# Moving eight of the first layer's twelve modulation blocks in between the projections

## The edit

Of the first layer's twelve blocks four (shift and scale) stay ahead of the norm. The other eight are put into the ring one behind each of the first eight projection weight slots. Such a block is multiplied after the slot's third job and turned after its fifth; it uses PSUM banks 6 and 7 and the end of `regA` instead of banks 0 and 1 and the end of `yT`. Each of the eight is copied to `modraw` by itself. VectorE makes `modv` in two parts, the second after the delta-net's convolution. The second layer's modulation stays as it was.

```diff
+MOD_HEAD = 2 * D // SLOTW
+
+def mod_beside(L, g, s):
+    c = MOD_HEAD + [(g2, s2) for g2 in ("ret", "hg", "at", "gd") for s2 in range(len(GROUP_SLOTS[g2]))].index((g, s))
+    return c if L == 0 and c < MOD_ITEMS else None
...
             if L == 0:
-                self.modulation(0)
+                self.modulation(0, 0, MOD_HEAD)
             for g in ("ret", "hg", "at", "gd"):
                 for s, (c0, w) in enumerate(GROUP_SLOTS[g]):
                     self.item(L, g, s)
-                    for j in proj_jobs(L, c0, w):
+                    c = mod_beside(L, g, s)
+                    if c:
+                        self.item(L, "ada", c)
+                    for at, j in enumerate(proj_jobs(L, c0, w)):
                         self.job(L, g, s, j)
...
+                        if c and at == 2:
+                            self.job(L, "ada", c)
+                            self.free(L, "ada", c)
                     self.free(L, g, s)
...
-        MODP = yT[:, 7, TOK - SLOTW:TOK]
+        def mod_home(L, c):
+            return (regA[:, 7168:7680], 6) if L == 0 and c >= MOD_HEAD else (yT[:, 7, TOK - SLOTW:TOK], 0)
...
         def mod_pe(pe, L):
             pe.wait_ge(sem("vecs_ready"), 5)
-            for c in range(MOD_ITEMS):
+            for c in range(MOD_HEAD):
                 mod_mm(pe, L, c)
                 if c:
                     mod_turn(pe, L, c - 1)
-            mod_turn(pe, L, MOD_ITEMS - 1)
+            mod_turn(pe, L, MOD_HEAD - 1)
...
-        def mod_keep(act, L):
-            act.wait_ge(sem("mod_turned"), MOD_ITEMS * (L + 1))
+        def mod_keep(act, L, first, end):
+            act.wait_ge(sem("mod_turned"), MOD_ITEMS * L + end)
             if L:
-                act.wait_ge(sem("mod_ready"), L)
-            nc.scalar.activation(modraw[:, :], ps(1, 96), ACT.Copy).then_inc(sem("mod_raw"), 1)
+                act.wait_ge(sem("mod_ready"), L + 1)
+            cols = slice(8 * first, 8 * end)
+            return nc.scalar.activation(modraw[:, cols], psum[:, mod_home(L, first)[1] + 1, cols], ACT.Copy)
...
                     ins.then_inc(sem("jobs_done"), 1)
+                    if c and at == 2:
+                        mod_mm(pe, L, c)
+                    elif c and at == 4:
+                        mod_turn(pe, L, c)
...
                     nc.scalar.activation(dst, src, ACT.Copy).then_inc(sem("proj_evac"), 1)
+                    if c and at == 2:
+                        mod_evac(act, L, c)
+                    elif c and at == 4:
+                        ins = mod_keep(act, L, c, c + 1)
+                        if c == MOD_ITEMS - 1:
+                            ins.then_inc(sem("mod_raw"), 1)
...
             nc.vector.memset(stat[:, 60:61], 0.0).then_inc(sem("gd_conv"), 1)
+            if L == 0:
+                mod_dve(dve, L, MOD_HEAD, MOD_ITEMS)
```

More of the change, by code:

```diff
@@ L182, in __init__ @@
             if L + 1 < DEPTH:
-                self.modulation(L + 1)
+                self.modulation(L + 1, 0, MOD_ITEMS)
             self.item(L, "gdwork")
@@ L199, in __init__, with modulation @@
             self.experts.append(len(self.items))
-    def modulation(self, L):
-        for c in range(MOD_ITEMS):
+    def modulation(self, L, first, end):
+        for c in range(first, end):
             self.item(L, "ada", c)
@@ L554, in mod_mm @@
                 g = 32 * (k % 4)
-                ins = nc.tensor.matmul(psum[g:g + 32, 0, :], csil[:, k, :], w[:, k, :], start=(k < 4), stop=(k >= 4))
+                ins = nc.tensor.matmul(psum[g:g + 32, mod_home(L, c)[1], :], csil[:, k, :], w[:, k, :], start=(k < 4), stop=(k >= 4))
             ins.then_inc(sem("jobs_done"), 1)
@@ L562, in mod_turn @@
                 o = 2 * (4 * c + f)
-                ins = nc.tensor.matmul(psum[:, 1, o:o + 2], MODP[:, P * f:P * f + P], tab("sel")[:, 0:2], start=True, stop=True)
+                rows, bank = mod_home(L, c)
+                ins = nc.tensor.matmul(psum[:, bank + 1, o:o + 2], rows[:, P * f:P * f + P], tab("sel")[:, 0:2], start=True, stop=True)
             ins.then_inc(sem("mod_turned"), 1)
@@ L577, in mod_evac, with mod_dve @@
                 act.wait_ge(sem("mod_turned"), MOD_ITEMS * L + c)
-            nc.scalar.activation(MODP, ps(0), ACT.Copy).then_inc(sem("mod_evac"), 1)
-        def mod_keep(act, L):
-            act.wait_ge(sem("mod_turned"), MOD_ITEMS * (L + 1))
+            rows, bank = mod_home(L, c)
+            nc.scalar.activation(rows, ps(bank), ACT.Copy).then_inc(sem("mod_evac"), 1)
+        def mod_keep(act, L, first, end):
+            act.wait_ge(sem("mod_turned"), MOD_ITEMS * L + end)
             if L:
-                act.wait_ge(sem("mod_ready"), L)
-            nc.scalar.activation(modraw[:, :], ps(1, 96), ACT.Copy).then_inc(sem("mod_raw"), 1)
+                act.wait_ge(sem("mod_ready"), L + 1)
+            cols = slice(8 * first, 8 * end)
+            return nc.scalar.activation(modraw[:, cols], psum[:, mod_home(L, first)[1] + 1, cols], ACT.Copy)
         def mod_act(act, L):
-            for c in range(MOD_ITEMS):
+            for c in range(MOD_HEAD):
                 mod_evac(act, L, c)
-            mod_keep(act, L)
-        def mod_dve(dve, L):
-            dve.wait_ge(sem("mod_raw"), L + 1)
+            mod_keep(act, L, 0, MOD_HEAD).then_inc(sem("mod_raw"), 1)
+        def mod_dve(dve, L, first, end):
+            dve.wait_ge(sem("mod_raw"), L + (1 if end == MOD_HEAD else 2))
             dve.wait_ge(sem("vecs_ready"), 3)
@@ L595, in mod_dve @@
                 dve.wait_ge(sem("xeT_ready"), EXPERTS * L)
-            dchain(nc.vector.tensor_tensor(modv[:, :, :], modraw[:, :].rearrange("p (k s) -> p k s", s=2),
-                                           bc_in(badaT[:, L, :], 2), ALU.add))
+            a, b = 4 * first, 4 * end
+            dchain(nc.vector.tensor_tensor(modv[:, a:b, :], modraw[:, 2 * a:2 * b].rearrange("p (k s) -> p k s", s=2),
+                                           bc_in(badaT[:, L, a:b], 2), ALU.add))
             for part, v in ((1, 0), (4, 2)):
-                m = modv[:, 8 * part:8 * part + 8, :]
-                dchain(nc.vector.tensor_scalar(m, m, 1.0, None, ALU.add))
-                dchain(nc.vector.tensor_tensor(m, m, bc_in(vecs[:, v, L, :], 2), ALU.mult))
-            for part, v in ((2, 1), (5, 3)):
[L603 to L606, removed]
+                if a <= 8 * part < b:
+                    m = modv[:, 8 * part:8 * part + 8, :]
+                    dchain(nc.vector.tensor_scalar(m, m, 1.0, None, ALU.add))
+                    ins = nc.vector.tensor_tensor(m, m, bc_in(vecs[:, v, L, :], 2), ALU.mult)
+                    if end > MOD_HEAD:
+                        dchain(ins)
+            for part, v in ((2, 1), (5, 3)):
+                if a <= 8 * part < b:
+                    m = modv[:, 8 * part:8 * part + 8, :]
+                    ins = nc.vector.tensor_tensor(m, m, bc_in(vecs[:, v, L, :], 2), ALU.mult)
+                    if part == 2:
+                        dchain(ins)
             ins.then_inc(sem("mod_ready"), 1)
@@ L642, in norm_evac_act @@
             act.wait_ge(sem("n1_turned"), before(L, "n1_turned") + i + 1)
-            act.wait_ge(sem("mod_ready"), L + 1)
+            act.wait_ge(sem("mod_ready"), 2 * L + 1)
             s = 0 if i < CT else 1
@@ L662, in norm_evac_dve @@
             if i == 0:
-                dve.wait_ge(sem("mod_ready"), L + 1)
+                dve.wait_ge(sem("mod_ready"), 2 * L + 1)
             s = 0 if i < CT else 1
@@ L1773, in gd_act @@
             if mods:
-                mod_keep(act, L + 1)
+                mod_keep(act, L + 1, 0, MOD_ITEMS).then_inc(sem("mod_raw"), 1)
             def tokens(i):
@@ L1998, in merge_pool @@
             pool.wait_ge(sem("yT"), ended("yT", L, "gd") + 1)
+            pool.wait_ge(sem("mod_ready"), L + 2)
             for q, (w, s, jj) in enumerate(ROWS):
@@ L2102, in merge_pe @@
             if L + 1 < DEPTH:
-                pe.wait_ge(sem("mod_raw"), L + 2)
+                pe.wait_ge(sem("mod_raw"), L + 3)
             for r, (n, half, i) in enumerate(merge_keys(L)):
@@ L2591, in _ @@
                 if L == 0:
-                    mod_dve(dve, L)
+                    mod_dve(dve, L, 0, MOD_HEAD)
                 norm_dve(dve, L)
@@ L2604, in _ @@
                 moe_dve(dve, L)
-                if L + 1 < DEPTH: mod_dve(dve, L + 1)
+                if L + 1 < DEPTH:
+                    mod_dve(dve, L + 1, 0, MOD_ITEMS)
                 post_dve(dve, L)
```

## The program it belongs to

```python
for l in range(DEPTH):                       # DEPTH = 2, D_MODEL = 1024, 512 + 256 tokens, F32
    mod_lat = (jax.nn.silu(c) @ w_ada[l] + b_ada[l])[:, None, :]          # w_ada[l]: 1024 x 6144
    mod_ctx = (jax.nn.silu(c_ctx) @ w_ada[l] + b_ada[l])[None, None, :]
    x_ctx, x_lat = hybrid_layer(x_ctx, x_lat, mod_ctx, mod_lat, ...)

def hybrid_layer(x_ctx, x_lat, mod_ctx, mod_lat, ...):
    sh_l, sc_l, gt_l, shf_l, scf_l, gtf_l = jnp.split(mod_lat, 6, axis=-1)     # the same for ctx
    h_lat = modulate(rmsnorm(x_lat, p['g_pre_mix']), sh_l, sc_l)               # h * (1 + sc) + sh
    y_ctx, y_lat = token_mixer(h_ctx, h_lat, ...)        # h @ w_in (3856 columns), four mixers, merge
    x_lat = x_lat + gt_l * rmsnorm(y_lat, p['g_post_mix'])
    f_lat = ec_moe(modulate(rmsnorm(x_lat, p['g_pre_ffn']), shf_l, scf_l), ...)
    x_lat = x_lat + gtf_l * rmsnorm(f_lat, p['g_post_ffn'])
```

## The kernel as it stood

| | |
|---|---|
| median time of 3 runs | 3977.59 us |
| the profiled execution | 3977.6 us, span 3975.3 us |
| TensorE matmul busy | 3299.3 us (83%) |
| VectorE, ScalarE, GpSimd busy | 842.5, 692.3, 574.4 us |
| bytes moved | 599.34 MB, 151 GB/s in the mean |
| chain that ended last | TensorE 72%, DMA 10%, VectorE 7%, ScalarE 5% |

### One profiled run, no edit

How to read it: one execution, slowest core, us unless ns; L and a number is a source line. 1 busy time by engine, 2 the same in 40 slices (tenths; PEclk the granted TensorE clock), 3 DMA queues, 4 the chain that set the end, 5 groups by cost and what they waited for, 6 DMA issues and landing times.

```text
span 3975.3 us, 40802 instructions
## 1 busy us (share of the span) xinstructions
PE 3299.3 (83%) x17118; PEld 1701.1 (43%) x17118; DVE 842.5 (21%) x1871; ACT 692.3 (17%) x1251; POOL 574.4 (14%) x832
## 2 busy tenths in 40 slices
PE   5997789848899997799998696799378999577775
PEld 2454467437444443333333454466164444222221
DVE  1003432343200004201110203432532001300001
ACT  2113321411200025000000313323211003100001
POOL 0100400211101100112221010500221110111111
PEclk8998756978899998899999898758677999799998
DMA  9010000360211114699998111000122111799997
GB/s 369 32 54 11 1 0 22 119 197 9 91 40 40 52 43 169 258 387 385 385 387 306 68 45 36 1 1 0 26 65 80 73 65 48 274 397 404 405 403 281
DMA packets 231593, 599.34 MB, mean 151 GB/s; under 512 B 47404, under 2 KB 56448, under 8 KB 231328
## 3 DMA queue, kind: packets, MB, share of 16 engines
q1 hardware_dynamic: 199328, 543.23, 35.7%
q0 software_dynamic: 18304, 51.00, 4.4%
q10 hardware_dynamic: 13824, 3.15, 0.4%
HBM read 566.40 MB, written 30.93 MB: 150 GB/s over the span
## 4 chain that ended last, share of the span: by engine, by line
PE 72%; DMA 10%; DVE 7%; ACT 5%; SPq 3%; issue 1%; POOL 1%; ACTq 0%; DVEq 0%; POOLq 0%
PE psum L2259 16%; PE psum L2111 14%; PE psum L701 12%; DMA ring<-w_exp_down 7%; PE psum L2143 4%; PE psum L2114 3%; PE psum L697 3%; PE psum L1382 2%; PE psum L1400 2%; SPq L503 2%; PE psum L1390 1%; PE psum L1185 1%; PE psum L925 1%; PE psum L555 1%; PE psum L1924 1%
## 5 line engine op out<-in xcount | busy, mean ns | idle before, releaser
L2111 PE MATMUL psum<-ring,hy 128*128 128x512 f32 x1280 | 562.4, 592 | 0.0
L2259 PE MATMUL psum<-ring,regA 128*32 128x256 f32 (+1 forms) x3072 | 460.2, 506 | 58.5 <-DMA ring<-w_exp_up 35.6
L701 PE MATMUL psum<-ring,hy 128*128 128x512 f32 (+3 forms) x1312 | 471.0, 522 | 23.4 <-ACT regA L734 20.1
L2259 PE MATMUL psum<-hy,regA 128*32 128x256 f32 (+1 forms) x3072 | 443.0, 494 | 51.3 <-DMA hy<-w_exp_gate 31.5
L2111 PEld LDWEIGHTS psum<-ring,hy 128*128 128x128 f32 x1280 | 243.2, 190 | 306.1 <-issue 306.1
L701 PEld LDWEIGHTS psum<-ring,hy 128*128 128x128 f32 x1312 | 253.8, 197 | 238.6 <-issue 199.2
L2259 PEld LDWEIGHTS psum<-ring,regA 128*32 128x32 f32 (+1 forms) x3072 | 152.8, 126 | 346.0 <-issue 235.8
L2259 PEld LDWEIGHTS psum<-hy,regA 128*32 128x32 f32 (+1 forms) x3072 | 152.2, 124 | 340.9 <-issue 254.0
L2016 POOL TENSOR_TENSOR regA<-regA,regB 128x512 f32<-128x512 f32 x60 | 75.7, 1261 | 609.2 <-DVE regB L2068 609.2
L2035 ACT ACTIVATE regB<-psum 128x512 f32<-128x512 f32 x80 | 47.8, 597 | 632.9 <-PE psum L2111 632.9
L2355 DVE TENSOR_TENSOR regA<-regA,psum 128x512 f32<-128x512 f32 (+1 forms) x48 | 27.3, 597 | 597.8 <-PE psum L2259 597.8
(11 more groups left out here) (410 smaller groups left out, 3591.8 us busy)
## 6 DMA issues: line engine op xcount, KB each, us to landing
hy<-w_exp_gate SPq DMA_DIRECT2D x60, 2048.0 KB, 13.0
ring<-w_exp_down SPq DMA_DIRECT2D x60, 2048.0 KB, 11.2
ring<-w_exp_up SPq DMA_DIRECT2D x32, 2048.0 KB, 12.5
hy<-w_exp_up SPq DMA_DIRECT2D x32, 2048.0 KB, 16.9
ring<-w_ada SPq DMA_DIRECT2D x24, 2048.0 KB, 9.8
ring<-w_merge SPq DMA_DIRECT2D x16, 2048.0 KB, 9.5
ring<-w_in SPq DMA_DIRECT2D x12, 2048.0 KB, 8.8
T<-w_branch SPq DMA_DIRECT2D x16, 512.0 KB, 3.6
```

The lines of the kernel that those rows point to most:

```text
L701: ins = nc.tensor.matmul(psum[:, n % 2, a:b], hT[:, k, tok_tile(j)], wt[:, k, a:b], start=(k == 0), stop=(k == KB - 1))
L2111: ins = nc.tensor.matmul(ps(r % 2), hT[:, k, tok_tile(i)], wm[:, k, :], start=(k == 0), stop=(k == KB - 1))
L2259: ins = nc.tensor.matmul(psum[cn * g:cn * g + cn, bank + j, 0:width], x[:, 4 * hf + k, c0:c0 + cn], w[:, k, width * g:width * g + width], ...
```

## Measured

The kernel needs nearly the same time, 0.4% less.

| | before | after |
|---|---|---|
| median of 8 runs each | 3977.2 us (3966.39 to 3983.58) | 3960.14 us (3953.27 to 3970.03) |
| ratio, 95% interval | 1 | 0.996 [0.9945, 0.9974] |
| span of the profiled execution | 3975.3 us | 3959.0 us |

The kernel became 17.1 us faster by the medians, 10 to 22 us by the interval.

What follows compares the result with a forecast made beforehand. It took one chain as the bound: twelve modulation blocks, the norm's evacuations, then projections where TensorE never waits. Terms -25.4 + 22.4 + 4 + 1 = +2 us gave 3979.5 us, range 3973 to 3988, within 0.2% at 0.80.

Steps and rivals of the forecast that it cites:

- what the head loses: Head before the norm: with four blocks ahead instead of twelve, the norm starts near 67.8 instead of 93.17; 25.4 us go.
- the hand-over to ScalarE that it called saved: Moved blocks: what is really saved is only this, about 0.8 us a block, and their share of the low clock.
- its two main terms: Head and projections: 25.4 us removed from the head, 22.4 us added to the projections.
- Transfers don't bind there after the fourth block: Where the change acts: weight transfers are no limit after the fourth block, whose weights stay in the same place.
- Added to the projections: TensorE's dense projection stream: each of eight moved blocks costs about 2.8 us, 22.4 us in all.
- Given back to the clock: Norm's turns and first projections, from about 76 us: they fall into the low-clock stretch, losing 3 to 5 us.
- The prediction's way to a slower kernel: Projections: low clock for some 20 us costs 10 us, blocks cost full 2.92 us, ending near 3989 us; slower 0.13.
- VectorE's second part: In front of the delta-net's loop: five added VectorE operations cost 1 us.

## Looking back

### Why the prediction was wrong

The forecast was 3979.5 us, no difference; measured were 3960.14 us, 17 us less.

**The main cause.** In the kernel before, the twelve modulation blocks (each 2 MB of weights, multiplied by a thin operand) stood in a head, the stretch in front of the norm, with nothing beside them that could hide their weights, and the transfers set their pace: at 405 to 409 GB/s a block started every 5.13 us from the fourth to the twelfth. In the projections a block costs 2.94 us of TensorE, and its transfer runs beside other products. Eight moved blocks should give 8 x (5.13 - 2.94) = 17.5 us, and 17.1 us were measured. With the transfers of eight blocks cut to an eighth the kernel before took 11.3 us less (6.0 to 17.5) and a block took 3.75 us: so some 11 us of the gain are time in which the head stood for its transfers. The rest, 8 x (3.75 - 2.94) = 6.5 us, is by the traces what a block spent waiting for ScalarE's evacuation in the head and does not in the stream. With filler products that raised the granted clock from 0.67 to 0.98 over 60 to 90 us, and the transfers left as they were, the kernel before took 3976.46 us against 3976.7, and its norm started 1.6 us earlier. So the pace came from the transfers, and at most 1.6 us of the head from the clock.

**The step that failed: what the head loses.** The prediction reckoned how much earlier the norm would start with four blocks ahead of it in place of twelve. It took the block at 58.80 us for the fourth and the one at 64.39 for its successor, and said that 25.4 us go. These are the rows of the chain of waits (the first two: start us, us, what) and, from ScalarE's timeline, the norm's first evacuations:

```profile
46.88 11.88 DMA ring<-w_ada
58.80 2.95 PE psum L555 x16
```

```profile
92.81 8.49 ACT L647 ACTIVATE hy<-psum,modv 128x128 f32<-128x128 f32 x24 [1.64 <-DVE modv L604]
```

It counted blocks in the chain of waits, but a chain lists only what the end was waiting for: it had nine of the twelve blocks, and one row of 11.88 us for a wait for weights from 46.88 to 58.80, during which the fifth and sixth block ran unseen. In the engine's own timeline the fourth block starts at 44.91 and the one at 58.80 is the seventh. From the start of the fourth block to the norm's first evacuation it was 47.9 us before and 7.0 us after: 40.9 us for eight blocks, 5.1 each. With an earlier fourth block (42.27, 2.6 us; it starts between 42.3 and 44.9 us in all six traces, so this may be chance) and a norm 0.8 us longer, the projections start 42.8 us earlier, not 25.4. This term was off by 17.4 us, of 19.4 us for the whole forecast; the other terms were off by some 4 us at most, partly against each other. The prediction's own figures were at odds with the count: in the chain five blocks follow the one at 58.80, not eight; 28.8 us for eight blocks would be 3.6 us each, less than the 3.75 us between undisturbed ones; and the hand-over to ScalarE that it called saved, about 0.8 us a block, is 6.4 us for eight, where its two main terms leave 25.4 - 22.4 = 3.0 us.

**"Transfers don't bind there after the fourth block".** Wrong for the same reason: the head was priced by its products and not by its bytes. The DMA engines moved 405 GB/s and a share of 1.05 from 60 to 90 us; that they never paused should have been read as the limit. Where TensorE shows few waits for weights beside such a share, TensorE was slowed too, by the low clock (blocks 6.28 us apart), and caught up later (3.75 us apart): the mean stayed 5.13. The Trainium skill (DMA: Bandwidth & Descriptors, "Where 436 GB/s comes from") puts the limit of one core's reads from memory at about 358 GB/s (a stack's rate shared by two cores) and that of the fabric at 435. The trace's 405 to 409 GB/s from 30 to 90 us lie above the first, and the measurement decides: a block takes 5.1 us, and not the 5.9 that is an estimate from the page's 358.

**Added to the projections: 22.4 us for eight blocks.** The prediction let a moved block cost 2.8 us of TensorE's dense stream. Nearly right, a little low. Five blocks in the first two groups added 14.7 us (2.94 each), and the two beside the delta-net's slots 5.9 us: nothing was absorbed there, though TensorE waits for other engines in that stage. The block beside attention's slot added 2.7 us. That makes 23.3 us. With the moved blocks' products left out of the kernel after, and the transfers kept, it took 3938.57 us, 21.6 us less.

**Given back to the clock: 4 us.** The prediction expected the norm's transposes and the first projections to fall into a stretch at the low clock. For the projections this is wrong: after the change the granted clock was 1.00 from the first projection on. The norm's transposes did fall into one (0.50 from 48 to 52 us), as they had in part before the change (0.58 from 92 to 94), and the norm took 9.3 us in place of 8.5, which is 0.8 us and not 4. The low stretch of before was not a matter of time that the work behind it would have to sit through: it came behind waits for weights, and when eight of those transfers were made small it did not come at all in the last ten blocks. The Trainium skill (TensorE: Matmul & The Clock Gate, "Part 1") says that the throttled state is the default and that activity lifts it; the traces agree in the dense projections, with 1.00, and less plainly in the head of before, where the clock stood at 0.50 from 60 to 80 us while the matmuls were busy for 17.48 us. The prediction's way to a slower kernel, the low clock through some 20 us of projections, fails on the same 1.00; the terms that it names give 3987 us (-25.4 + 23.4 + 10 + 1), and not its 3989.

**VectorE's second part: 1 us.** This is the computing of the moved blocks' share of `modv`, put in front of the delta-net's loop. It stands in the trace as five operations of about 0.2 us. From the start of the delta-net's loop to the merge the lead fell by some 2.4 us, and by another 2.2 us to the end. Whether those operations cause the first was not tried; single executions of one kernel spread over 17 us, so the second may be chance.

The sum as the traces have it: -42.8 + 23.3 + 3.2 = -16.3 us between the two spans. The 3.2 us came between the second group and attention's projection (-1.4), between the last projections and the merge (2.4) and behind it (2.2); their cause was not tried.

### What to carry to other kernels

Before pricing what a moved piece leaves behind, look at the DMA share of that stretch: here, at 1.05, a block's cost was its bytes (5.13 us) and not its instructions (2.94 us), and moving it to where TensorE is busy and the DMA idle saved the difference. Count repeated work in an engine's timeline, never in the chain of waits, which leaves out every repetition that the end did not wait for. A low clock beside a saturated DMA need not be the limit: here it came behind the waits, and raising it gave 1.6 us in the head and nothing that shows in the total.

### What was not expected of the hardware

In the kernel before, the low clock between the fourth and the twelfth block came behind short waits for weights (1.26 us at 52.82 and 1.45 us at 58.80), with TensorE waiting little otherwise. Its stretches from 60 to 80 and from 80 to 90 us (stretch, its length, then TensorE, its weight loads, VectorE, ScalarE, GpSimd, the granted clock, DMA share, GB/s):

```profile
60.00:80.00 20.00, 17.48 (x84) 7.45 (x74) 0.00 (x0) 1.79 (x3) 0.00 (x0) 0.50 1.05 409
80.00:90.00 10.00, 7.58 (x64) 4.30 (x60) 0.00 (x0) 1.79 (x3) 0.00 (x0) 1.00 1.05 398
```

So the clock stood at the lower of its two levels (1.2 of 2.4 GHz) for 20 us in which TensorE's matmuls were busy for 17.48 of 20 us. When two dense products were put behind each block from the fourth on, it did not fall between the fifth block and the twelfth, and with small transfers, where only waits of up to 0.84 us for ScalarE were left, it did not fall there either.

Waits for weights are not all that goes before a low clock. In the run with the dense products the third block and the start of the fourth stood at 0.50 (38 to 46 us), each behind a wait of 0.84 us for ScalarE. In the run with small transfers, after 36 us of blocks at 1.92 us, the clock fell to 0.50 in the norm's transposes (79 to 83 us). In the kernel after, the first two blocks took 3.64 and 3.33 us, as long as at the low level, in stretches where the granted clock is given as 1.00. Why it stayed low through 20 busy microseconds in the kernel before was not tried.
